# An expert mixture on 32-column tiles, with experts put in order by tokens and their weight chunks addressed at run time

## The edit

The 8 experts are ordered on the chip by their number of tokens, and a permutation puts the fullest beside the emptiest, the second fullest beside the second emptiest, and so on. A pair now has 160 slots: 32 for the emptier expert, 64 for the fuller one, 32 that go to either (`larger`, to the fuller one if it has at least 64 tokens more), and 32 for the fuller one whose matmuls are split over four column quarters of the array. All matmuls of the pair run on 32-column tiles. Since the order of experts is known only when the router has run, the chunks' addresses are loaded from `order` by SyncE; the first 12 chunks of the mixture are asked for after `order_at`, and the load of 6 chunks ahead of it is gone. The loop in SyncE before it is one round shorter. The bodies of weight selection, evacuation and activation follow the new widths.

```diff
@@ -121,7 +121,11 @@
     out["iota"] = np.broadcast_to(np.arange(16), (128, 16))
     out["group"] = np.broadcast_to(np.arange(16) // 4, (128, 16))
     out["tri"] = p <= q
-    out["slots"] = np.broadcast_to(np.arange(128), (128, 128))
+    places = [0, 7, 1, 6, 2, 5, 3, 4]
+    out["places"] = np.broadcast_to(np.array(places), (128, E1))
+    firsts = np.arange(E1) // 2 * (MOE1_CH // (E1 // 2)) + np.arange(E1) % 2
+    out["firsts"] = np.broadcast_to(firsts, (128, E1))
+    out["slots"] = np.broadcast_to(np.arange(96), (128, 96))
     out["eps"] = np.broadcast_to(np.array([EPS, 1e-12, 64e-5]), (128, 3))
...
@@ -449,6 +455,10 @@
 
         more = A[:, 10000:10000 + RING * CHUNK_COLS].rearrange("p (r n) -> p r n", r=RING)
 
+        def first_chunk(eng, place):
+
+            return eng.value_load(order[0:1, place:place + 1], min_val=0, max_val=MOE1_CH - 12 * BLOCKS_1 // (E1 // 2) + 1)
+
         @block.sync
         def _(sp):
             for n in range(RING):
@@ -460,13 +470,23 @@
                 dst, landed = (ring, chunk_in[n]) if n < RING else (more, more_in[n - RING])
                 sp.dma_start(dst[:, n % RING, :], src).then_inc(landed.handle, 16)
 
-            with sp.Fori(1, FIRST_AT // RING + 1) as again:
+            with sp.Fori(1, FIRST_AT // RING) as again:
                 for n in range(RING):
                     ask(n, (again - 1) * RING + n + 1, again * RING + n)
 
-            with sp.Fori(1, BLOCKS_1) as i:
-                for n in range(2 * RING):
-                    ask(n, (i - 1) * 12 + (FIRST_AT + n + 1), i * 12 + (FIRST_AT + n))
+            sp.wait_ge(order_at.handle, 1)
+            blocks = BLOCKS_1 // (E1 // 2)
+            for p in range(E1 // 2):
+                first = [first_chunk(sp, 2 * p + j) for j in range(2)]
+                if p == 0:
+
+                    for n in range(2 * RING):
+                        ask(n, FIRST_AT - (RING - n - 1 if n < RING else 0),
+                            first[n % 2] + (FIRST_AT + n // 2 * 2))
+                with sp.Fori(1 if p == 0 else 0, blocks) as b:
+                    for n in range(2 * RING):
+                        ask(n, b * 12 + ((p * blocks - 1) * 12 + FIRST_AT + n + 1),
+                            first[n % 2] + b * 12 + (FIRST_AT + n // 2 * 2))
 
             at = FIRST_AT + MOE1_CH
             for n in range(RING):
...
@@ -1756,10 +1776,6 @@
...
-                a.wait_ge(*dve_done.all())
-                a.wait_ge(*evac.all())
-                for n in range(RING):
-                    load_more(a, FIRST_AT, n, more_in[n])
 
...
@@ -2179,6 +2195,10 @@
 
             return ap.rearrange("p t (e j) -> p t e j", j=2)[:, :, :, j]
 
+        sel_, xs_ = carve(8192, [2, 160]), carve(22300, [KD, 160])
+        splitT_ = flat(gT)[:, 512:640]
+        QUARTERS = [slice(32 * q, 32 * q + 32) for q in range(4)]
+
         def moe_shared(E, F, stream_at, combine, gate, aside):
...
+
+            def in_order(ap, n):
+
+                return tt(product[:, 0:n, :, :], ap.unsqueeze(2).to_broadcast([128, n, E, E]),
+                          moved.unsqueeze(1).to_broadcast([128, n, E, E]), ALU.mult)
 
             def slots_of():
 
-                position(E, pos, tot, spill)
-                both = spill.rearrange("p (e j) -> p e j", j=2)
-                tt(picked[:, :, 0], both[:, :, 0], both[:, :, 1], ALU.is_ge).then_inc(*dve_done.next())
-                link(tt(picked[:, :, 1], both[:, :, 0], both[:, :, 1], ALU.is_lt))
-                link(tt(own, pos, over(pick, 2), ALU.mult))
-                for j in range(2):
-                    ts(field(1 + j, P), of_pair(pos, j), -1.0, None, ALU.add).then_inc(*dve_done.next())
-                link(tt(field(0, P), of_pair(own, 0), of_pair(own, 1), ALU.add))
-                link(ts(field(0, P), field(0, P), -1.0 - SLOTS, None, ALU.add))
+                cp(vals[:, 3, :], C("firsts")).then_inc(*dve_done.next())
+                position(E, pos, tot, count)
+                link(stt(key, count, 16.0, C("iota")[:, 0:E], ALU.mult, ALU.subtract))
+                link(tt(beats, over(key, E), along(key, E), ALU.is_gt))
+                link(red(rank, beats, AX.X, ALU.add))
+                link(tt(moved, over(rank, E), along(C("places"), E), ALU.is_equal))
+                link(in_order(vals, 4))
+                link(red(sorted_, product, AX.X, ALU.add))
+                cp(order[0:1, :], sorted_[0:1, 3, :]).then_inc(*order_at.next())
+                by_two = sorted_[:, 2, :].rearrange("p (e j) -> p e j", j=2)
+                tt(less, by_two[:, :, 0], by_two[:, :, 1], ALU.subtract).then_inc(*dve_done.next())
+                pos_a, pos_b = [of_pair(sorted_[:, 0:2, :], j) for j in range(2)]
+                ts(field(1, P), pos_b, -1.0, None, ALU.add).then_inc(*dve_done.next())
+                ts(field(2, P), pos_a, -1.0, None, ALU.add).then_inc(*dve_done.next())
+                link(tt(diff, pos_a, pos_b, ALU.subtract))
+                link(ts(extra, less, 64.0, None, ALU.is_ge))
+                link(stt(diff, diff, 64.0, over(extra, 2), ALU.subtract, ALU.mult))
+                link(stt(field(0, P), pos_b, 33.0, diff, ALU.subtract, ALU.add))
...
             def spilled():
 
-                link(ts(cap, pick, float(SLOTS), float(SLOTS), ALU.mult, ALU.add))
+                by_two = cap_of.rearrange("p (e j) -> p e j", j=2)
+                ts(by_two[:, :, 0], extra, 32.0, 96.0, ALU.mult, ALU.add).then_inc(*dve_done.next())
+                ts(less, extra, -1.0, 1.0, ALU.mult, ALU.add).then_inc(*dve_done.next())
+                link(ts(by_two[:, :, 1], extra, -32.0, 64.0, ALU.mult, ALU.add))
...
@@ -2258,8 +2304,8 @@
                     v.wait_ge(gathered.handle, p * 4 + at["gathered"])
                 v.wait_ge(cur_at.handle, p + (at["cur"] + (1 if first else 2)))
                 for t in range(2):
-                    for u in range(3):
-                        last = ts(sel[:, t, 64 * u:64 * u + 64], slots, cur[:, 2 * u + t:2 * u + t + 1],
+                    for u, (n, w) in enumerate(((0, 32), (32, 32), (64, 96))):
+                        last = ts(sel_[:, t, n:n + w], slots[:, 0:w], cur[:, 2 * u + t:2 * u + t + 1],
                                   None, ALU.is_equal)
                 last.then_inc(sel_at.handle, 1)
...
@@ -2291,8 +2339,8 @@
                     pe.wait_ge(hidT_at.handle, p * (3 * NB) + at["hT"])
                 for k in range(KD):
                     for t in range(2):
-                        last = mm(bank[k // 2][:, k % 2 * 192:k % 2 * 192 + 192],
-                                  htok[:, t, k * 128:k * 128 + 128], sel[:, t, :],
+                        last = mm(bank[k // 2][:, k % 2 * 160:k % 2 * 160 + 160],
+                                  htok[:, t, k * 128:k * 128 + 128], sel_[:, t, :],
                                   start=t == 0, stop=t == 1)
                     if k % 2:
                         last.then_inc(gathered.handle, 1)
...
+                                  selwT[QUARTERS[q], S:2 * S], start=False, stop=d == 1)
+                        if d == 1 and q >= 2:
+                            last.then_inc(scattered.handle, 1)
 
             def y_out(v, p):
                 v.wait_ge(used.handle, p * (12 * NB) + (at["used"] + 12 * NB))
                 for d in range(2):
                     cp(ybuf[:, d, :], bank[5 + d][:, :]).then_inc(y_at.handle, 1)
-                cp(ysplit, bank[7][:, :]).then_inc(y_at.handle, 1)
+                cp(ysplit[:, 0:256], bank[7][:, 0:256]).then_inc(y_at.handle, 1)
 
             def add_up(v, p):
 
...
@@ -2377,25 +2425,34 @@
                     for h in range(2):
                         n = 4 * m + 2 * h
                         a, b = [chunk(n + j).rearrange("p (k f) -> p k f", k=4) for j in range(2)]
+
+                        def shared_up(k):
+                            for q in range(4):
+                                last = mm(bank[2 + m][QUARTERS[q], 0:128], xs_[:, 4 * h + k, 128:160],
+                                          a[:, k, 128 * q:128 * q + 128], start=h == k == 0,
+                                          stop=h == 1 and k == 3)
+                            if k == 3:
+                                last.then_inc(used.handle, 2)
+                        apart = first and m == h == 0
                         for k in range(4):
                             start, end = h == k == 0, h == 1 and k == 3
                             if first and m == 0 and k % 2 == 0:
                                 pe.wait_ge(xg_at.handle, p * 4 + (at["xg"] + 2 * h + k // 2 + 1))
-                            mm(bank[m][64:128, :], xs[:, 4 * h + k, 64:128], a[:, k, :], start, end)
-                            last = mm(bank[m][0:64, :], xs[:, 4 * h + k, 0:64], larger_of(n, 512 * k),
-                                      start, end)
-                        if h == 1:
-                            last.then_inc(up_at.handle, 1)
-                        if first and m == h == 0:
```

(128 more changed lines are left out.)

## What the kernel has to compute

```python
def moe_swiglu(h, router_w, router_b, w1, w3, w2):
    logits = (h @ router_w).astype(jnp.float32) + router_b.astype(jnp.float32)
    top_v, top_i = lax.top_k(logits, TOP_K)
    probs = jax.nn.softmax(top_v, axis=-1)
    combine = jnp.sum(jax.nn.one_hot(top_i, N_EXPERTS, dtype=jnp.float32) * probs[..., None], axis=-2)
    out = jnp.zeros_like(h)
    for e in range(N_EXPERTS):
        out = out + combine[..., e:e + 1].astype(h.dtype) * swiglu(h, w1[e], w3[e], w2[e])
    return out
```

## Baseline

| | before |
|---|---|
| median of 3 runs | 2591.14 us (2589.96 to 2599.2) |
| the profiled execution's own time | 2587.38 us |
| its span | 2585.6 us |
| PE busy | 2419.4 us (94%) |
| DVE / ACT busy | 552.1 us (21%) / 429.9 us (17%) |
| chain that ended last | PE 89%, DVE 6%, ACT 3% |
| bytes read | 657.11 MB, 255 GB/s over the span |

### Profiler output for the unedited kernel

One profiled execution on the slowest core, in us unless ns is written; L12 is line 12 of the kernel. 1 busy time (PEld: TensorE's weight loads), 2 busy tenths in 40 slices (PEclk: granted clock), 3 DMA queues, 4 the chain that ended last, 5 costly groups with the idle time before them and its releaser, 6 DMA issues.

```text
span 2585.6 us, 37599 instructions
## 1 busy us (share of the span) xinstructions
PE 2419.4 (94%) x15604; PEld 1518.9 (59%) x15605; DVE 552.1 (21%) x1176; ACT 429.9 (17%) x821; POOL 35.1 (1%) x28
## 2 busy tenths in 40 slices
PE   7998899999999888999999999999998897777998
PEld 5787778888787765444444444455445556564544
DVE  2234221001234333000100010010003314812222
ACT  2223211001133213001110110010002134221101
POOL 0001100000001100000000000000000000000000
PEclk9999999999999989999999999999999998889999
DMA  8335453443334564999899989989992112646996
GB/s 338 130 136 207 163 198 123 154 147 131 130 129 178 199 263 194 385 394 393 327 382 393 370 350 384 393 329 387 393 392 89 49 49 100 243 171 283 422 422 287
DMA packets 92010, 659.79 MB, mean 255 GB/s; under 512 B 10112, under 2 KB 11520, under 8 KB 12288
## 3 DMA queue, kind: packets, MB, share of 16 engines
q1 hardware_dynamic: 87840, 636.52, 63.1%
q10 hardware_dynamic: 4064, 21.67, 2.1%
HBM read 657.11 MB, written 1.05 MB: 255 GB/s over the span
## 4 chain that ended last, share of the span: by engine, by line
PE 89%; DVE 6%; ACT 3%; issue 2%; DMA 0%; DVEq 0%; ACTq 0%
PE bank L439 87%; PE bank L2405 1%; DVE arena L3525 1%; PE bank L2411 0%; DVE arena L720 0%; DMA hT<-pos_dram 0%; DVE arena L3469 0%; DVE xT L835 0%; PE bank L1139 0%; ACT L815 0%; ACT arena L812 0%; PE bank L1698 0%; ACT arena L815 0%; DVE arena L3496 0%; DVE arena L3364 0%
## 5 line engine op out<-in xcount | busy, mean ns | idle before, releaser
L439 PE MATMUL bank<-arena 64*64 64x64 f32 (+7 forms) x7472 | 846.8, 359 | 42.1 <-DVE arena L3525 12.9
L439 PEld LDWEIGHTS bank<-arena 64*64 64x64 f32 (+3 forms) x7472 | 479.3, 148 | 409.9 <-issue 328.8
L439 PE MATMUL bank<-hT,ring 128*128 128x256 f32 (+1 forms) x2432 | 591.7, 404 | 19.6 <-ACT hT L745 10.7
L439 PEld LDWEIGHTS bank<-hT,ring 128*128 128x128 f32 x2432 | 470.0, 194 | 129.2 <-issue 66.6
L439 PE MATMUL bank<-ring,arena 128*64 128x256 f32 (+3 forms) x3088 | 531.9, 501 | 5.9 <-DVE weight L2896 3.3
L439 PEld LDWEIGHTS bank<-ring,arena 128*64 128x64 f32 (+1 forms) x3088 | 231.4, 138 | 307.7 <-issue 266.4
L439 PE MATMUL bank<-arena,ring 128*128 128x256 f32 (+3 forms) x944 | 206.3, 380 | 1.6 <-issue 1.6
L439 PEld LDWEIGHTS bank<-arena,ring 128*128 128x128 f32 (+3 forms) x944 | 171.5, 184 | 34.0 <-issue 4.6
L2452 DVE TENSOR_TENSOR arena<-arena,bank 128x512 f32<-128x512 f32 x28 | 19.2, 687 | 758.6 <-PE bank L439 758.6
L439 PE MATMUL bank<-arena,const 128*128 128x256 f32 (+4 forms) x240 | 69.5, 442 | 34.4 <-ACT arena L698 10.8
L439 PE MATMUL bank<-ring,hT 128*32 128x512 f32 x576 | 78.3, 648 | 21.1 <-ACT hT L638 13.0
(11 more groups left out here) (369 smaller groups left out, 1106.2 us busy)
## 6 DMA issues: line engine op xcount, KB each, us to landing
ring<-stream_dram SPq DMA_DIRECT2D x402, 1024.0 KB, 7.1
arena<-stream_dram SPq DMA_DIRECT2D x204, 1024.0 KB, 8.6
arena<-stream_dram ACTq DMA_DIRECT2D x12, 1024.0 KB, 13.7
arena<-late_dram ACTq DMA_DIRECT2D x1, 2432.0 KB, 8.3
const<-const_dram ACTq DMA_DIRECT2D x1, 1664.0 KB, 11.9
xT<-x_dram ACTq DMA_DIRECT2D x1, 1024.0 KB, 14.9
hT<-ctx_dram ACTq DMA_DIRECT2D x1, 1024.0 KB, 5.7
late<-late_dram ACTq DMA_DIRECT2D x1, 1024.0 KB, 7.6
```

Source lines behind the costliest of these rows:

```text
L439: return nc.tensor.matmul(out, lhsT, rhs, start=start, stop=stop)
```

## A guess before measuring

TensorE bounds the first mixture before, transfers after: 835 us from about 1002 to 1840 us, then the last half block and scatter to 1855 instead of 1954, stated as 96 us earlier, giving 2496 us, range 2478 to 2532.

## Timing with the edit

Change in run time: -3.4%.

The changed kernel took 2502.97 us (median of 4 runs, 2502.62 to 2506.49) against 2591.05 us before: ratio 0.9657, 95% interval 0.9635 to 0.9678. That is 88.1 us less. The execution profiled after took 2506.49 us.

A forecast was written before the change was run, and what follows sets the result against it.

The forecast's parts named there:

- TensorE sets the pace before: First expert mixture, kernel before: TensorE busy throughout each 12-chunk block of 32.1 us, while the DMA queue waits for buffers.
- Four 32-column tiles run at once, and a block falls to about 27 us, or 28 to 29 if weight loads weigh: First mixture's matmuls: fewer streamed columns cut TensorE's block by about a sixth; doubled small weight loads may keep 28 to 29.
- Then the transfers bound the mixture, at 29.8 us a block and 835 us in all: First mixture after the change: chunk transfers at 422 GB/s set the pace, 12.58 MB a block, 352 MB for 336 chunks.
- Gathers and scatters are hidden behind the 12 buffers: Between pairs of the first mixture: gathers and scatters, about 44 us before, add nothing to the 835 us of transfers.
- The lost head start of 12 chunks counts: Start of first mixture: 12 chunks no longer lie in memory; the first is asked for near 1001 us, transfers start about 1002.
- The sort adds about 2 us: Routing ahead of the first mixture: sorting experts on DVE adds about 2 us, inside the wait for the chunks.
- The overflow pass: Slower case: some pair's tokens exceed capacity, all 336 chunks pass again, another 835 us, about 3330 us; chance of slower 0.05.
- The sum: Whole kernel: first mixture ends near 1855 us instead of 1954, stated as about 96 us earlier, giving 2496 us.

## Review

### Why the prediction came out right, and where it was off

The measured time, 2502.97 us, lies in the predicted range of 2478 to 2532 us, 7 us above the predicted 2496. The main cause of the outcome is that TensorE streams fewer columns a block in the first mixture: the smaller tiles alone, with the tokens still sorted but the old addresses and the early load put back, brought 2594.6 us down to 2488.0. Ordering, run-time addresses and the lost early load alone left it at 2596.5 us, a ratio of 1.0008 [0.9996, 1.0021] to the kernel before.

**TensorE sets the pace before.** Right. With only half of every chunk transferred, the kernel before took 2595.3 us against 2594.6, and its mixture 942.9 us against 942.5.

**Four 32-column tiles run at once, and a block falls to about 27 us, or 28 to 29 if weight loads weigh.** Right. Where no chunk was waited for, a block took 27.63 us instead of 32.09. Fewer columns alone would give some 26.7 (an estimate: five sixths of 32.09); most of the rest is no weight load but a new wait of 0.69 us a block for VectorE, 19.2 us over the mixture, which the prediction did not have. The evidence came from another stage of the kernel before, where 32-column matmuls left 114 ns a record against 219 ns for 64-column ones. The Trainium skill, TensorEngine Tiling (Array Packing), section Theoretical Speedup, gives a factor of up to 4 for a small dimension of at most 32 and up to 2 for at most 64; the records here agree (219 / 114 = 1.92 between the two).

**Then the transfers bound the mixture, at 29.8 us a block and 835 us in all.** Right in size, wrong in kind for more than half of the mixture. In the first pair and in the last three blocks the chain that ended last runs through a transfer, at 29.82 us a block; in between it stays on TensorE, at 27.63 us. With half of every chunk transferred the mixture took 823.2 us, so full transfers cost 23.5 us over TensorE's own sum: 16.1 in the first pair, 6.0 in the fourth, 1.3 in the two between. In numbers: 942.5 us before, 119.3 off by the smaller tiles, 23.5 given back, 846.7 after. TensorE's own sum and the 835 us of transfers lie only 12 us apart, so the forecast came out close although the limit was another one for much of the time; that much of it is luck.

**Gathers and scatters are hidden behind the 12 buffers.** This step failed in part. At the two jumps back to the next pair TensorE stands still for 6.5 and 6.6 us on top of the work between pairs. The buffers then fill, and the transfers fall to 387 and 382 GB/s in the 30 and 20 us behind. From the first chunk asked for to the last one landed the transfers took 846.7 us (1013.7 to 1860.4), where the prediction had 838 (1002 to 1840). The last landing was followed by 10.9 us where 15 were allowed. So the mixture lasted 846.7 us against 843 predicted (1011.56 to 1855).

**The lost head start of 12 chunks counts.** Right in kind, half in size. Put back, with fixed addresses, it brought 15.0 us (2503.0 to 2488.0, the mixture 846.7 to 833.9) where 12 chunks at 2.49 us are 30. All of it came in the first pair, 210.2 us instead of 223.6; the other three pairs took 623.6 and 623.1. In the first pair TensorE's own pace takes over, and at its end the buffers fill up in either case.

**The sort adds about 2 us.** The size was right: the routing grew from 17.1 to 19.1 us. That it lies inside the wait for the chunks was wrong: TensorE's wait for VectorE ahead of the gather grew from 3.27 to 5.25 us, the one ahead of the first block stayed (3.32 and 3.28 us) and ends with VectorE both times, and with the first 12 chunks loaded early again the routing still took 19.2 us. So the sort moved the first block by its own 2 us, and the chunks were not what it waited for.

**The overflow pass**, which would have made the kernel slower by some 835 us, did not run: the bytes read were 657.10 MB after 657.11 before, and a second pass over all chunks would have added 352 MB.

**The sum.** 96 us were forecast and 88.1 measured. The forecast has a slip in it: a mixture that ends at 1855 us instead of 1954 is 99 us earlier, and not 96. The mixture gave 95.8 us, the routing took 2.0 of it and the stages behind it 1.8, which leaves 92.0; 19 later runs of the kernel before had a median of 2594.63 us, 91.7 over the changed kernel. The 3.6 us between 91.7 and 88.1 are scatter of the kernel before: its median was 2591.05 us in the four runs beside the changed kernel, and its single runs reach from 2587.71 to 2599.2. In the profiled execution the stages ahead of the routing were 11.1 us longer than before, but the same point of the program came at 985.7, 989.7 and 990.4 us in three executions with the old mixture and at 987.0, 992.6 and 996.5 in three with the new one, with the code ahead of it all but unchanged. The two groups overlap, so these traces do not show it as an effect of the change.

### What to carry to other kernels

Before trading array columns for time, compute both limits of a stage per block: here 32.1 us of TensorE against 29.8 of transfers meant that a cut to 27.6 pays only about half of itself in a block that waits for transfers, and that anything ahead of the first transfer, free until then, starts to count. Buffers fill in the pauses of the compute engine, which gives part of that back (95.8 of 119.3 us came through here) and wipes out a head start (it was gone after the first pair). So read the limit pair by pair in the chain that ended last, not from a mean. When one engine gets faster, look also for work of another that its longer stages had hidden: 0.69 us of VectorE in each of 28 blocks are 19.2 us here, nearly as much as the transfers cost. To measure an engine's own sum, halve the bytes of each transfer and leave all else as it is.

### What the hardware showed that was not expected

TensorE stood for microseconds where its program jumped back to the next pair, and longer with the transfer queues full. The first of the two waits, in the timeline of TensorE of the kernel after:

```profile
1223.90 17.87 PE L445 MATMUL bank<-arena 128*32 128x512 f32 x160
1248.23 10.40 PE L445 MATMUL bank<-ring,arena 128*32 128x512 f32 x128 [6.46 <-issue]
```

and the same place of the kernel with half of every chunk:

```profile
1222.75 11.66 PE L445 MATMUL bank<-ring,arena 128*32 128x512 f32 x128 [3.85 <-issue]
```

With transfers at 422 GB/s the wait was 6.46 us, with them at 4 GB/s 3.85 us. The second jump repeats it (6.63 and 3.77 us), and so does the kernel with small tiles and the early load (6.59 and 6.47 us). The kernel before, whose mixture has half as many matmul records (5336 against 10236), showed no wait at its jumps, nor does the kernel after where it jumps back from block to block within a pair. The queue of instructions moved one packet and two in the stretches of the two waits shown, and none from 1245 to 1252 us around the first jump of the kernel before; it also moved one from 1660 to 1670 us in the kernel after, where TensorE did not wait. This is consistent with a fetch of instructions; that the length of the loop's body brings it about was not tried. The Trainium skill, Runtime: NRT & Kernel Launch, section Instruction fetch mechanics, says that a taken branch whose target lies outside the current window has to fetch the target page by a transfer before it can go on. The trace agrees as far as these numbers go.

The wait costs more than its own length. After TensorE had come to a stand the granted clock fell from the full 2.4 GHz to the lower level of 1.2 GHz: it was 1.00 from 1240 to 1244 us and 0.50 from 1246 to 1250 us of the kernel after. The 128 records behind the jump took 10.40 us, where the same 128 at the start of the fourth pair, with no wait ahead of them, took 8.95.

The transfers themselves held 419 GB/s over 847 us, where the kernel before, 422 GB/s in two slices of its last mixture, made 367 GB/s over its first.

The time of one and the same kernel goes with the mean granted clock, by up to 11 us: over 19 executions of the kernel before the mean clock ran from 0.966 to 0.971 and the time from 2599.04 to 2587.71 us, the shortest at the highest clock.
